# A decoder layer's routing stage: mixing, shared gate/up and down from rounded parts, a ring of three normed tiles, and the first expert parts made there

## The chip, the core and the metric

The kernel runs on one core of a Trainium2 chip. The metric is device time in microseconds (us); less is better.

## What is computed

One layer of a hybrid decoder, for 1,104 tokens (16 meta, 1,024 prompt, 64 sample) of 1,024 features, all in float32. Two branches (latent attention and a gated recurrence) are gated, summed and mixed; then come a norm, a mixture of experts with a shared expert, and a second norm:

```
mix = (sigmoid(gA) * (A @ W_brA) + sigmoid(gB) * (B @ W_brB)) @ W_out
x   = LN1(alpha*x + mix)
x   = LN2(alpha*x + MoE(x))
MoE(x) = sum over the 8 best of 64 experts of gate_e * swiglu_e(x) + shared swiglu(x)
swiglu(x) = (silu(x @ w_gate) * (x @ w_up)) @ w_down          (inner width 256)
```

The 8 experts of a token are those with the largest sigmoid(x @ router_w) + bias.

## The kernel before

It runs in stages on all engines: attention, recurrence, merge (the gated sum, `stage_merge`), routing (`stage_route`), experts (`stage_experts`) and the last norm (`stage_out`). Each engine has its own list of instructions, in program order; semaphores tie the lists together. The token rows are cut into nine tiles of 128 (the last has 80), and for the shared expert into three chunks of 368 columns (CH).

**Two kinds of product.** TensorE multiplies float32 operands as they are (two MATMUL instructions each in the trace), or operands of the type float32r (one each). Where the kernel uses float32r, an operand v is cut into a rounded part hi, which ScalarE makes with a copy, and a low part lo = v - hi, which VectorE makes with a subtraction; a product is then three: hi·hi, hi·lo, lo·hi. Merge and experts work this way throughout.

**The routing stage before** (L1889 to L2318). The list of TensorE runs over i = 0 .. 10: mix(i), turn(i-1), places(i-2), route(i-1).

- mix(i) (L2023) multiplies tile i of the merged rows with W_out into two banks of 512 columns: eight slabs k, of which two from parts (L2039 to L2041) and six as float32 (L2029). Hence 12 float32 products and 12 float32r MATMULs a tile.
- VectorE's norm(i) (L2196) adds alpha·x, takes mean and variance, and scales; the normed tiles x1 stay in memory, each in its own place. ScalarE gives the root (L2158).
- turn(i) (L2044) transposes a normed tile, ScalarE and VectorE copy the halves to xT (L2136), route(i) (L2054) gives its logits, ScalarE the sigmoid (L2164).
- choose(i) (L2214) finds the eight experts of each token on VectorE, places(i) (L2064) counts on TensorE, enter(i) (L2232) makes slots; GpSimd writes them to a table in HBM with eight indirect DMAs a tile (L1998).
- VectorE's order in a round is: part_rows(i+1) (L2183, the low part of the next tile), copy of tile i-1, norm(i), enter(i-2), choose(i-1) (L2255 to L2268).

The shared expert follows: gate and up for two halves f of the inner width, three chunks n, eight slabs k, all float32 (L2077, 96 products), each half for all chunks at once; sigmoid on ScalarE (L2169), two products on VectorE (L2248, L2253). In between VectorE works out the surplus blocks of overfull experts (L2272 to L2294). Then down: nine tiles, two banks, two slabs, all float32 (L2130, 36 products), and VectorE adds alpha·x1 (L2314).

The SyncE queue loads x tile by tile, then w_shared, then stores the normed tiles (L1961), loads the shared down weights (L1959) and five blocks of expert weights (L1964); when the table is complete, 16 of its 32 loads (L1975), ScalarE's queue the other 16 (L2177). SyncE then runs a loop of small loads for the surplus blocks (L1987) and after that stores the nine result tiles (L1990). GpSimd gathers the first two experts' rows (L2015), once VectorE has scaled the indices (quarters, L2305).

**The expert stage** begins with a prelude: rounding and parting of gate and up of expert 0 and 1 and down of expert 0 (L2786 to L2793, L2868 to L2876), in between the transposes of the gathered rows (L2590, L2598), the small products (L2606) and the large ones (L2627); turn_h (L2635) ends the prelude of expert 0. Then a loop over 64 experts runs (L2606, L2627, L2648 on TensorE), with the weights loaded two experts ahead.

Of the kernel before, what the change touches and what calls it, by code (L numbers as in the profile page):

```python
# [26 lines left out]
T = TP + TS  # L27
# [1861 lines left out]
def stage_route(nc, S, I, O):  # L1889
# [26 lines left out]
    x_in, x1_out = [sem("o_x0"), sem("o_x1")], sem("o_out")  # L1916
# [5 lines left out]
    KS = MIX_SPLIT  # L1922
    w_hi, w_lo = S.split.take(KS, DM), S.split.take(KS, DM)
    m_hi, m_lo = S.split.take(2, KS, 128), S.split.take(2, KS, 128)
    w_rounded, w_parted, m_rounded, m_parted = sem("o_whi"), sem("o_wlo"), sem("o_mhi"), sem("o_mlo")
    wd, y = wout[:, 0:2], wout[:, 2:5]
    hT, sg = S.merged[:, 0:2], S.merged[:, 2]
# [18 lines left out]
    def _(sp):  # L1946
        sp.dma_start(wr.rearrange("p k n -> p (k n)"), I["router_w"]).then_inc(w_in, 16)
        for dst, name in ((gb[:, 0], "ln1_g"), (gb[:, 1], "ln1_b"), (bias, "router_bias"), (eoff, "c_eoff"), (pid[:, 0:1], "c_pid"),
                          (token, "c_token"), (before, "c_before"), (evens[0:1], "c_evens")):
            sp.dma_start(dst, I[name]).then_inc(c_in, 16)  # L1950
        for i in range(NT):
# [3 lines left out]
        sp.dma_start(S.w_shared.rearrange("p j k n -> p (j k n)"), I["w_shared"]).then_inc(shared_in, 16)  # L1955
        for i in range(NT):
            if i == NT - 1:
                sp.wait_ge(mix_full, NT)
                sp.dma_start(wd.rearrange("p k n -> p (k n)"), I["w_sh_down"]).then_inc(wd_in, 16)  # L1959
            sp.wait_ge(x1_ready, i + 1)  # L1960
            sp.dma_start(S.x1_dram[128 * i:128 * i + rows(i)], S.x1[i][0:rows(i)]).then_inc(x1_out, 16)  # L1961

        for n, j, name in ((0, 0, "w_exp_gate"), (0, 1, "w_exp_up"), (1, 0, "w_exp_gate"), (1, 1, "w_exp_up"), (0, 2, "w_exp_down")):
            sp.dma_start(X.raw[n][j], I[name][n]).then_inc(X.raw_in[j][n], 16)  # L1964
        slots = S.table.rearrange("(r e) w -> r (e w)", e=EXPERTS)
# [22 lines left out]
        for i in range(NT):  # L1988
            sp.wait_ge(y_ready, i + 1)
            sp.dma_start(S.y_dram[128 * i:128 * i + rows(i)], y[0:rows(i), i % 3]).then_inc(y_out[i % 3], 16)  # L1990
        sp.wait_ge(x1_out, 16 * NT)

    @block.gpsimd
    def _(pool):
# [7 lines left out]
        pool.wait_ge(x1_out, 16 * NT)  # L2002
        pool.wait_ge(full, 4)
# [18 lines left out]
    def _(pe):  # L2022
        def mix(i):  # L2023
# [3 lines left out]
            for c in range(2):  # L2027
                for k in range(KS, KD):
                    pe.matmul(PS[0:r, 2 * (i % 2) + c], S.merged[:, k, 128 * i:128 * i + r], wout[:, k, 512 * c:512 * (c + 1)],  # L2029
                              start=(k == KS), stop=False)  # L2030
            pe.wait_ge(m_parted, i + 1)
            for c in range(2):
                cut = slice(512 * c, 512 * (c + 1))
                for k in range(KS):
                    if i == 0 and c == 0:
                        pe.wait_ge(w_parted, k + 1)
                    hi, lo = m_hi[:, i % 2, k, 0:r], m_lo[:, i % 2, k, 0:r]
                    bank = PS[0:r, 2 * (i % 2) + c]
                    pe.matmul(bank, hi, w_hi[:, k, cut], start=False, stop=False)  # L2039
# [279 lines left out]

class ExpertBuffers:

# [905 lines left out]
```

## Time and profile before

| | |
|---|---|
| Median of 3 runs | 2287.26 us (2286.9 to 2289.33) |
| The profiled execution's own time | 2296.65 us |
| Its span | 2294.5 us |
| Mean granted TensorE clock over the span | 0.953 of full speed |
| Busy: TensorE, VectorE, ScalarE, GpSimd | 91%, 61%, 45%, 36% |
| Routing stage, first to last instruction | 1084.3 to 1329.1 us |
| Expert stage begins | 1331.2 us |

The profile is of one execution; starts are us from its span's start. PE is TensorE's matrix products, PEld its weight loads (they overlap the products), DVE VectorE, ACT ScalarE, POOL GpSimd, SP SyncE; SPq and ACTq are the DMA issues of a queue, which aren't counted as busy. Matmuls are pipelined and their ends modelled, so the pace of a run of them is read from starts. A few records of matmuls are missing.

### The profile page before, as it was taken

Reading aid. Unit: us, or ns where it says so; the run is one execution under the profiler, and the core shown is the slowest. Engines: PE = TensorE matmul, PEld = TensorE weight load, DVE = VectorE, ACT = ScalarE, POOL = GpSimd, SP = SyncE. Lnnn points to the kernel's source line nnn. Section 1 sums busy time; section 2 is a strip of 40 time slices with the busy share of each in tenths; the row PEclk is TensorE's granted clock in tenths of the full one; section 3 lists DMA queues with packets and bytes.
Section 4 is the critical chain, followed back from the end, with each engine's and each line's share of the span. In section 5 each row is a group of like instructions: output and inputs, shape, how many; then the busy total and the mean of one; then the engine's idle time right before and its main releaser. Section 6 shows DMA issues by size and latency. Waiting matters only on the chain. (4 is left out here: it accounts for less than half of the span.)

```text
span 2294.5 us, 45433 instructions
## 1 busy us (share of the span) xinstructions
PE 2082.6 (91%) x17456; PEld 1648.3 (72%) x17456; DVE 1393.3 (61%) x2625; ACT 1034.4 (45%) x1648; POOL 820.6 (36%) x932
## 2 busy tenths in 40 slices
PE   7999899899967799999999989999999999999950
PEld 7666566679956699999555557777777777777730
DVE  4678555422077545454575377877877877777616
ACT  3355443322144323333121047667677676676612
POOL 0111221000043000000145237766667767767644
PEclk9999899899978799999999999999999999999985
DMA  4000234321010445443125169999999999999984
GB/s 160 14 1 1 104 140 155 97 65 46 1 56 3 137 162 190 143 151 95 46 65 196 39 237 317 334 310 315 342 314 319 341 324 324 329 323 323 319 284 178
DMA packets 102446, 418.93 MB, mean 183 GB/s; under 512 B 24957, under 2 KB 35338, under 8 KB 72370
## 3 DMA queue, kind: packets, MB, share of 16 engines
q1 hardware_dynamic: 63282, 319.86, 38.4%
q0 software_dynamic: 38512, 96.46, 16.2%
q8 instruction: 75, 1.23, 0.2%
q10 hardware_dynamic: 544, 1.11, 0.1%
q14 instruction: 33, 0.27, 0.0%
HBM read 371.04 MB, written 59.96 MB: 188 GB/s over the span
## 5 line engine op out<-in xcount | busy, mean ns | idle before, releaser
L2627 PE MATMUL banks<-split 128*128 128x512 f32 x1536 | 367.5, 395 | 0.0
L2817 DVE TENSOR_TENSOR split<-mix,split 128x2048 fp32r<-128x2048 f32 x128 | 292.5, 2287 | 115.2 <-ACT split L2728 115.2
L2535 POOL DMA_INDIRECT y_rows<-mix x128 | 325.3, 2541 | 96.7 <-issue 81.1
L2627 PEld LDWEIGHTS banks<-split 128*128 128x128 f32 x1536 | 283.3, 188 | 70.0 <-issue 12.9
L2728 ACT CAST split<-mix 128x2048 fp32r<-128x2048 f32 x128 | 244.0, 1908 | 0.0
L1998 POOL DMA_INDIRECT slot_table<-route x72 | 69.3, 962 | 462.1 <-DVE route L2244 442.6
L1771 PE MATMUL banks<-merge_split 128*128 128x368 f32 x1152 | 203.3, 333 | 5.0 <-DVE merge_split L1836 5.0
L1771 PEld LDWEIGHTS banks<-merge_split 128*128 128x128 f32 x1152 | 197.1, 190 | 5.4 <-DVE merge_split L1836 5.4
L2648 PE MATMUL banks<-split 128*128 128x512 f32 x768 | 186.4, 392 | 4.6 <-DVE split L2817 4.6
L2480 POOL DMA_INDIRECT hq<-x_rows,mix x124 | 143.2, 1155 | 76.1 <-POOL mix L2472 55.2
L2648 PEld LDWEIGHTS banks<-split 128*128 128x128 f32 x768 | 145.3, 189 | 35.0 <-DVE split L2817 4.8
L2471 POOL COPY mix<-mix 128x2 int32 (+1 forms) x126 | 121.4, 964 | 103.1 <-DMA y_rows<-mix 83.6
L2817 DVE TENSOR_TENSOR split<-mla,split 128x2048 fp32r<-128x2048 f32 x64 | 145.9, 2280 | 2.0 <-ACT split L2728 2.0
L2753 ACT COPY mix<-banks 128x512 f32<-128x512 f32 x128 | 75.1, 587 | 117.0 <-PE banks L2648 117.0
L2728 ACT CAST split<-mla 128x2048 fp32r<-128x2048 f32 x64 | 122.7, 1916 | 0.0
L1758 PE MATMUL banks<-merge_split 128*128 128x368 f32 x576 | 106.1, 334 | 8.1 <-DVE merge_split L1836 4.6
L1822 ACT ACTIVATE merge_rest<-banks 128x368 f32<-128x368 f32 x48 | 22.9, 478 | 191.6 <-PE banks L1771 191.6
L1103 PE MATMUL banks<-inputs_split 128*128 128x512 f32 (+1 forms) x432 | 103.3, 402 | 5.4 <-DVE inputs_split L1177 5.3
L2821 DVE TENSOR_TENSOR split<-banks,split 128x512 fp32r<-128x512 f32 x128 | 82.5, 686 | 39.0 <-ACT split L2732 39.0
L1758 PEld LDWEIGHTS banks<-merge_split 128*128 128x128 f32 x576 | 99.1, 191 | 8.8 <-DVE merge_split L1840 4.8
L1103 PEld LDWEIGHTS banks<-inputs_split 128*128 128x128 f32 (+1 forms) x432 | 81.0, 188 | 27.5 <-DVE inputs_split L1177 6.1
L1119 PE MATMUL banks<-inputs_split 128*128 128x368 f32 x576 | 96.8, 330 | 0.0
(414 smaller groups left out, 3951.8 us busy)
## 6 DMA issues: line engine op xcount, KB each, us to landing
mix<-in_w_exp_down SPq DMA_DIRECT2D x70, 1024.0 KB, 7.1
mla<-in_w_exp_gate SPq DMA_DIRECT2D x35, 1024.0 KB
mla<-in_w_exp_up SPq DMA_DIRECT2D x35, 1024.0 KB
mix<-in_w_exp_gate SPq DMA_DIRECT2D x35, 1024.0 KB, 8.0
mix<-in_w_exp_up SPq DMA_DIRECT2D x35, 1024.0 KB, 11.3
raw<-in_w_merge SPq DMA_DIRECT2D x32, 768.0 KB, 4.3
merge_rest<-in_w_merge SPq DMA_DIRECT2D x15, 768.0 KB, 4.2
raw<-in_w_cols SPq DMA_DIRECT2D x11, 512.0 KB, 4.4
```

What stands on the lines that cost most here:

```text
L1103: ins = pe.matmul(PS[0:rows(i), 4 + u % 4], x[a][:, k, 128 * i:128 * i + rows(i)], w[:, p % 4, b, 512 * (k % 2):512 * (k % 2 + 1)], start= ...
L1119: ins = pe.matmul(bank3(g)[:, n], cols[:, a, k], x[b][:, k, CH * n:CH * (n + 1)], start=(k == 0 and j == 0), stop=(k == KD - 1 and j == 2))
L1758: ins = pe.matmul(branch_bank(u), w[u % WR][:, a, GATE + 128 * k:GATE + 128 * (k + 1)], b[:, e, c, k], start=(k == 0 and t == 0), stop=(k ...
L1771: ins = pe.matmul(gate_bank(u), w[u % WR][:, a, 128 * k:128 * (k + 1)], x[:, c, k], start=(k == 0 and t == 0), stop=(k == KD - 1 and t == 2))
L2471: pool.tensor_copy(dst[:, s, 0:2].bitcast(I32), ent_main[:, bass.ds(at, 1)].rearrange("p a w -> p (a w)").bitcast(I32)).then_inc(sem, 1)
L2480: pool.indirect_dma_start(out=dst[:, s], out_offset=None, in_=src, in_offset=bass.IndirectOffsetOnAxis(ap=gi[:, s, 2 * hf:2 * hf + 1].bitc ...
L2535: pool.indirect_dma_start(out=dst, in_=src[:, s], in_offset=None, compute_op=ALU.add, out_offset=bass.IndirectOffsetOnAxis(ap=si[:, s, 2 * ...
L2627: ins = pe.matmul(PS[:, MBANK].rearrange("p (j n) -> p j n", j=2), xr[:, a, k], wr[:, s, GATE:UP + 1, b, DEXP * k:DEXP * (k + 1)], start=( ...
L2648: ins = pe.matmul(PS[:, DBANK[c]], hr[:, a, f], wdr[:, b, at:at + 512], start=(f == 0 and j == 0), stop=(f == 1 and j == 2))
L2728: act.copy(parts(s, j)[:, HI], raw[s][j]).then_inc(rounded[j], 1)
L2817: dve.tensor_tensor(parts(s, j)[:, LO], raw[s][j], parts(s, j)[:, HI].bitcast(F32), ALU.subtract).then_inc(parted[j], 1)
L2821: dve.tensor_tensor(half(xr[:, LO], r), turned(r), half(xr[:, HI], r).bitcast(F32), ALU.subtract).then_inc(xr_parted[r], 1)
```

## The change

All products of the routing stage, but for logits and counts, are made from rounded parts. Rounded parts lie in buffers of their own; the low part is written over the value it came from (merged rows, W_out, w_shared, xT). Only three normed tiles are kept (x1[i] lies in slot i mod 3): each is stored to HBM in its round, norm(i) waits for the store of tile i-3, and for the last step six tiles are loaded back (`tile_back`) while tiles 6 to 8 are still there; the tiles are therefore finished in the order 0, 1, 2, 6, 7, 8, 3, 4, 5. The shared expert goes chunk by chunk, in six units u = 2n + f, each with sigmoid, two products, rounding and parting. ScalarE's queue stores the result tiles and, between these, rounds gate and up of expert 0 and gate of expert 1 (`FIRST_PARTS`); VectorE makes their low parts. That work is gone from the expert stage's prelude, in which the small rows are transposed first. SyncE loads w_shared behind the first two x tiles, and gate and up of expert 1 only after the last gate/up product. The diff, cut to its core:

```diff
+    def tile_back(eng, p):
+
+        i = SEQ_OUT[p]
+        if p >= 6:
+            eng.wait_ge(y_out[p % 3], 16)
+        else:
+            eng.wait_ge(x1_out[i % 3], 16 * (i // 3 + 1))
+        eng.dma_start(y[p][0:rows(i)], S.x1_dram[128 * i:128 * i + rows(i)]).then_inc(back[p % 3], 16)
...
+        def store_x1(i):
+            sp.wait_ge(x1_ready, i + 1)
+            sp.dma_start(S.x1_dram[128 * i:128 * i + rows(i)], S.x1[i][0:rows(i)]).then_inc(x1_out[i % 3], 16)
+
...
-            sp.dma_start(S.x1_dram[128 * i:128 * i + rows(i)], S.x1[i][0:rows(i)]).then_inc(x1_out, 16)
-
-        for n, j, name in ((0, 0, "w_exp_gate"), (0, 1, "w_exp_up"), (1, 0, "w_exp_gate"), (1, 1, "w_exp_up"), (0, 2, "w_exp_down")):
+            if i == 1:
+                sp.dma_start(S.w_shared.rearrange("p j k n -> p (j k n)"), I["w_shared"]).then_inc(shared_in, 16)
+            if i >= 2:
+                store_x1(i - 2)
...
+        sp.wait_ge(mix_full, NT)
...
+        def expert_in(n, j, name):
             sp.dma_start(X.raw[n][j], I[name][n]).then_inc(X.raw_in[j][n], 16)
+
...
+        sp.wait_ge(full, 4 * NCH)
+        expert_in(1, 0, "w_exp_gate")
+        expert_in(1, 1, "w_exp_up")
...
-            for c in range(2):
-                for k in range(KS, KD):
-                    pe.matmul(PS[0:r, 2 * (i % 2) + c], S.merged[:, k, 128 * i:128 * i + r], wout[:, k, 512 * c:512 * (c + 1)],
...
+            for k in range(KD):
+                if i == 0:
+                    pe.wait_ge(w_parted, k + 1)
+                for c in range(2):
+                    cut = slice(512 * c, 512 * (c + 1))
+                    hi, lo = m_hi[:, i % 2, k, 0:r], merged_parts[:, k, 128 * i:128 * i + r]
+                    out = PS[0:r, 2 * (i % 2) + c]
+                    pe.matmul(out, hi, w_hi[:, k, cut], start=(k == 0), stop=False)
+                    pe.matmul(out, hi, w_lo[:, k, cut], start=False, stop=False)
+                    ins = pe.matmul(out, lo, w_hi[:, k, cut], start=False, stop=(k == KD - 1))
             ins.then_inc(mix_full, 1)
 
...
+        def shared(n, g):
+
             f, j = g // 2, g % 2
+            if g == 0:
+                pe.wait_ge(x_parted, n + 1)
+            if n == 0:
+                pe.wait_ge(ws_parted, g + 1)
+                pe.wait_ge(sum_ready, NT - 1 if g < 2 else NT)
+            elif j == 0:
+                pe.wait_ge(gate_free, 2 * (n - 1) + f + 1)
+            else:
...
-                                start=(k == 0), stop=(k == KD - 1))
-            if n == NCH - 1:
-                ins.then_inc(full, 1)
+                hi, lo = ws_hi[g][:, k], ws_lo[:, j, k, 128 * f:128 * (f + 1)]
+                pe.matmul(bank(g), hi, x_hi[n][:, k], start=(k == 0), stop=False)
...
+                for g in range(4):
+                    shared(0, g)
...
+                shared(1, 0)
+                shared(1, 1)
...
+        shared(1, 2)
+        shared(1, 3)
+        shared(2, 0)
+        shared(2, 1)
...
+        shared(2, 2)
+        shared(2, 3)
+        pe.wait_ge(wd_parted, 1)
+        pe.wait_ge(h_parted, 4)
+        for p, i in enumerate(SEQ_OUT):
...
+            if p == 0:
+                pe.wait_ge(blocks_ready, 1)
+            if p == 2:
+                pe.wait_ge(h_ready, 5)
+            if p == 3:
+                pe.wait_ge(h_parted, 6)
+            if p >= 4:
+                pe.wait_ge(y_ready, p - 3)
...
+                    pe.matmul(out, hi, wd_hi[:, f, cut], start=(f == 0), stop=False)
+                    pe.matmul(out, hi, wd_lo[:, f, cut], start=False, stop=False)
+                    ins = pe.matmul(out, lo, wd_hi[:, f, cut], start=False, stop=(f == 1))
...
+        def round_x(n):
+            if n == 0:
+                act.wait_ge(mix_full, 7)
+            if n == 1:
+                act.wait_ge(mix_full, NT)
+            if n == 2:
+                act.wait_ge(full, 4)
+            act.copy(x_hi[n], S.xT[:, :, chunk(n)]).then_inc(x_rounded, 1)
+
+        def shared_unit(u):
+
+            n, f = u // 2, u % 2
+            act.wait_ge(full, 4 * n + 2 * f + 1)
+            if u >= 2:
+                act.wait_ge(h_parted, u - 1)
+            act.activation(h[f], bank(2 * f), ACT.Sigmoid).then_inc(sig_ready, 1)
+            act.wait_ge(h_ready, u + 1)
+            act.copy(hT_hi[:, f, chunk(n)], h[f]).then_inc(h_rounded, 1)
...
                 round_rows(i + 1)
+            if 4 <= i < 8:
+                round_shared(i - 4)
+            if i >= NT - 1:
+                round_x(i - NT + 1)
+            if i == NT:
+                shared_unit(0)
+                shared_unit(1)
             if i:
...
+        shared_unit(2)
+        act.wait_ge(wd_in, 16)
+        act.copy(wd_hi, wd).then_inc(wd_rounded, 1)
+        for u in range(3, 6):
+            shared_unit(u)
...
+        def round_first(e, j):
+            act.wait_ge(X.raw_in[j][e], 16)
+            act.copy(X.wr[:, e, j, 0], X.raw[e][j]).then_inc(X.rounded[j], 1)
+
+        for p, i in enumerate(SEQ_OUT):
+            act.wait_ge(y_ready, p + 1)
+            act.dma_start(S.y_dram[128 * i:128 * i + rows(i)], y[p][0:rows(i)]).then_inc(y_out[3 if 3 <= p < 6 else p % 3], 16)
+            if p in (1, 3, 5):
+                round_first(*FIRST_PARTS[p // 2])
+            if 2 <= p < 5:
+                tile_back(act, p + 4)
...
             dve.wait_ge(m_rounded, i + 1)
-            dve.tensor_tensor(m_lo[:, i % 2, :, 0:rows(i)], mixed(i), m_hi[:, i % 2, :, 0:rows(i)].bitcast(F32), ALU.subtract).then_inc(m_parted, 1)
...
+            dve.tensor_tensor(merged_parts[:, :, 128 * i:128 * i + rows(i)], mixed(i), m_hi[:, i % 2, :, 0:rows(i)].bitcast(F32), ALU.subtract).then_inc(m_parted, 1)
...
+            if i >= 3:
+                dve.wait_ge(x1_out[i % 3], 16 * (i // 3))
...
+        def shared_hidden(u):
+
+            n, f = u // 2, u % 2
+            dve.wait_ge(sig_ready, u + 1)
+            dve.tensor_tensor(h[f], h[f], bank(2 * f), ALU.mult).then_inc(gate_free, 1)
+            dve.wait_ge(gate_free, u + 1)
+            dve.wait_ge(full, 4 * n + 2 * f + 2)
+            dve.tensor_tensor(h[f], h[f], bank(2 * f + 1), ALU.mult).then_inc(h_ready, 1)
+            dve.wait_ge(h_rounded, u + 1)
+            dve.tensor_tensor(hT_lo[:, f, chunk(n)], h[f], hT_hi[:, f, chunk(n)].bitcast(F32), ALU.subtract).then_inc(h_parted, 1)
...
+            if i == NT:
+                part_x(1)
+                shared_hidden(0)
+                shared_hidden(1)
...
-                shared_gate(0)
...
+                part_x(2)
...
+            if 4 <= i < 8:
+                part_shared(i - 4)
+            if i == NT - 1:
+                part_x(0)
...
+        shared_hidden(2)
...
-        shared_gate(1)
+        shared_hidden(3)
+        dve.wait_ge(wd_rounded, 1)
+        dve.tensor_tensor(wd_lo, wd, wd_hi.bitcast(F32), ALU.subtract).then_inc(wd_parted, 1)
+        shared_hidden(4)
...
+        shared_hidden(5)
...
+        for p, i in enumerate(SEQ_OUT):
+            r, at = rows(i), (6, 4, 2, 0)[p % 4]
+            if p == 4:
                 quarters()
...
+            dve.wait_ge(row_full, p + 1)
+            if not 3 <= p < 6:
+                dve.wait_ge(back[p % 3], 16 * (p // 6 + 1))
+            else:
+                dve.wait_ge(x1_out[i % 3], 16 * (NT // 3))
+            dve.scalar_tensor_tensor(y[p][0:r], y[p][0:r], ALPHA, PS[0:r, at:at + 2].rearrange("p b c -> p (b c)"),
...
                                      ALU.mult, ALU.add).then_inc(y_ready, 1)
+            if p in (2, 5, 7):
+                part_weights(*FIRST_PARTS[(2, 5, 7).index(p)])
...
 
-        first_turns(0)
+        turn_rest(0, 0)
+        turn(0, 0, 0, first=True)
+        turn(0, 0, 1, first=True)
         gate_up(0, 0, first=True)
         first_turns(1)
...
             act.copy(spare[:, j:j + 1], S.ident[:, 0:1]).then_inc(part_copied, 1)
-        round_weights(0, 0, GATE)
         round_half(0, 0, 0)
         round_half(0, 0, 1)
-        round_weights(0, 0, UP)
         sigmoid_rest(0, 0)
-        round_weights(1, 0, GATE)
         round_weights(1, 0, UP)
         round_weights(0, 0, DOWN)
```

## Rows read from the trace of the kernel before

**Rows 1.** Windows: length, busy us (count) of PE, PEld, DVE, ACT, POOL; granted clock; DMA; GB/s

```profile
1084.00:1232.00 148.00, 141.74 (x545) 82.79 (x546) 94.37 (x392) 31.69 (x49) 45.72 (x48) 1.00 0.27 90
1232.00:1297.00 65.00, 62.98 (x247) 39.32 (x247) 33.26 (x197) 4.54 (x7) 25.29 (x28) 1.00 0.25 92
1297.00:1328.00 31.00, 30.81 (x72) 12.98 (x70) 10.58 (x13) 0.00 (x0) 5.85 (x14) 1.00 0.48 169
```

**Rows 2.** Timeline of PE, one tile of mixing: start, us, line, operation, [idle before <- releaser]

```profile
1097.45 10.46 PE L2029 MATMUL banks<-mix 128*128 128x512 f32 x24
...
1107.98 0.39 PE L2040 MATMUL banks<-mix_split 128*128 128x512 f32 x1
...
1110.52 1.03 PE L2051 MATMUL banks<-base,raw 128*128 128x128 f32 x8
...
1114.24 10.52 PE L2029 MATMUL banks<-mix 128*128 128x512 f32 x24
```

**Rows 3.** Timeline of VectorE, end of one tile's round and start of the next

```profile
1157.75 0.43 DVE L2185 TENSOR_TENSOR mix_split<-mix,mix_split 128x256 fp32r<-128x256 f32 x1
1161.99 0.69 DVE L2136 COPY route<-banks 128x512 f32<-128x512 f32 x1 [3.81 <-PE banks L2051]
```

**Rows 4.** Windows: 100 us of the loop over the experts

```profile
1552.00:1652.00 100.00, 99.63 (x958) 78.92 (x949) 79.94 (x93) 69.34 (x92) 70.42 (x74) 1.00 0.99 330
```

**Rows 5.** Timeline of PE, 368 columns: float32r in the merge stage, float32 in gate/up

```profile
1066.63 12.15 PE L1771 MATMUL banks<-merge_split 128*128 128x368 f32 x72
...
1244.30 20.01 PE L2077 MATMUL banks<-route,hq 128*128 128x368 f32 x64
```

**Rows 6.** Groups by line and shape: busy us, mean ns of one | idle before

```profile
L2148 ACT CAST mix_split<-mix 128x1024 fp32r<-128x1024 f32 x2 | 2.0, 1042 | 5.0 <-PEq L3052 5.0
...
L2189 DVE TENSOR_TENSOR mix_split<-mix,mix_split 128x1024 fp32r<-128x1024 f32 x2 | 2.4, 1222 | 1.4 <-ACT mix_split L2148 1.4
...
L2728 ACT CAST split<-mla 128x2048 fp32r<-128x2048 f32 x2 | 3.8, 1901 | 0.0
...
L2817 DVE TENSOR_TENSOR split<-mla,split 128x2048 fp32r<-128x2048 f32 x2 | 4.6, 2288 | 2.0 <-ACT split L2728 2.0
```

**Rows 7.** Timeline of PE after the loop, behind a pause

```profile
2182.81 4.57 PE L2648 MATMUL banks<-split 128*128 128x512 f32 x12 [4.64 <-DVE split L2817]
```

**Rows 8.** Windows: the stretch behind that pause

```profile
2182.80:2187.40 4.60, 4.59 (x16) 3.47 (x20) 0.00 (x0) 0.59 (x1) 3.21 (x2) 0.63 0.41 51
```

**Rows 9.** Timelines of PE, VectorE and the queues of ScalarE and SyncE around the last step

```profile
1228.22 0.35 SPq L1959 DMA_DIRECT2D mix<-in_w_sh_down  x1
...
1279.93 12.38 ACTq L2177 DMA_DIRECT2D mix<-slot_table  x16
...
1294.78 21.00 SPq L1987 DMA_DIRECT2D mix<-slot_table  x24
...
1296.67 31.14 PE L2130 MATMUL banks<-mix 128*128 128x512 f32 x72 [1.56 <-DVE mix L2253]
...
1327.85 1.22 DVE L2314 SCALAR_TENSOR_TENSOR mix<-route,banks 80x1024 f32<-80x1024 f32 x1 [2.21 <-PE banks L2130]
```

**Rows 10.** Timeline of VectorE: last tile entered, then the surplus blocks, first and last instruction

```profile
1265.64 0.21 DVE L2235 SCALAR_TENSOR_TENSOR route<-banks,route 80x64 f32<-80x64 f32 x1
...
1268.58 0.21 DVE L2272 TENSOR_SCALAR route<-banks 128x64 f32<-128x64 f32 x1
...
1279.61 0.14 DVE L2294 CAST base<-route 1x1 int32<-1x1 f32 x1
```

**Rows 11.** Timeline of PE in the prelude of the expert stage

```profile
1331.26 0.63 PE L2590 MATMUL banks<-base,hq 128*128 128x128 f32 x4 [3.45 <-PEq L3044]
...
1336.13 3.64 PE L2606 MATMUL banks<-mla,mix 128*32 128x128 f32 x64 [3.58 <-DVE mix L2825]
1339.70 5.75 PE L2627 MATMUL banks<-split 128*128 128x512 f32 x24
...
1349.82 0.61 PE L2635 MATMUL banks<-base,mix 128*128 128x128 f32 x2 [3.28 <-DVE mix L2841]
```

More of the change, by code:

```diff
@@ L1987, in _ @@
                     sp.dma_start(dst, src).then_inc(X.mini_in, 16)
[L1988 to L1991, printed above, removed]
+        for j in range(3):
+            sp.wait_ge(x1_out[j], 16 * (NT // 3))
     @block.gpsimd
@@ L2001, in _ @@
         pool.wait_ge(scattered[1], 16 * TOPK * (NT // 2))
-        pool.wait_ge(x1_out, 16 * NT)
-        pool.wait_ge(full, 4)
+        for j in range(3):
+            pool.wait_ge(x1_out[j], 16 * (NT // 3))
+        pool.wait_ge(full, 4 * NCH)
         for n in range(2):
@@ L2358, in __init__ @@
         self.ent_in, self.gi_ready = S.keep("e_en"), S.keep("e_gi")
+        self.rounded, self.parted = ([S.keep(f"e_{n}{j}") for j in range(3)] for n in ("hi", "lo"))
+        self.wdr, self.xr, self.hr = S.expert_split.take(2, 2 * DM), S.expert_split.take(2, KD, MAIN), S.expert_split.take(2, 2, MAIN)
+        self.wr = S.expert_split.take(2, 2, 2, 2 * DM)
         self.x1_quarters = S.x1_dram.rearrange("t (q c) -> (t q) c", q=4)
         self.y_quarters = S.y_dram.rearrange("t (q c) -> (t q) c", q=4)
-        self.stored = [S.keep(f"d_yo{j}") for j in range(3)]
+        self.stored = [S.keep(f"d_yo{j}") for j in range(4)]
 def stage_experts(nc, S, I, O):
@@ L2377, in stage_experts @@
     si_ready, passed = sem("e_si"), sem("e_ps")
-    rounded, parted = ([sem(f"e_{n}{j}") for j in range(3)] for n in ("hi", "lo"))
+    rounded, parted = X.rounded, X.parted
     xr_full, xr_rounded, xr_parted = sem("e_xrf"), sem("e_xrh"), [sem("e_xrl0"), sem("e_xrl1")]
@@ L2550, in body @@
                 scatter(s, it, n, first)
-        for j in range(3):
-            pool.wait_ge(X.stored[j], 16 * 3)
+        for j in range(4):
+            pool.wait_ge(X.stored[j], 16 * (2 if j < 3 else 3))
         pool.sem_inc(y_free[0], 1)
@@ L2867, in _ @@
         dve.memset(h_rest[2 * REST:128], 0.0)
-        part_weights(0, 0, GATE)
         copy_rest(0, 0)
@@ L3117, in build @@
         S.shut(4)
-        S.split = S.space("mix_split", MIX_SPLIT * (2 * DM + 4 * 128), F32R)
-        a = S.arena = S.space("route")
-        S.xT = a.take(KD, T)
-        x1 = a.take(NT - 3, DM)
-        S.x1 = [S.raw[:, DM * i:DM * (i + 1)] if i < 3 else x1[:, i - 3] for i in range(NT)]
+        S.expert_split = S.space("split", SPLIT, F32R)
+        S.shut(4)
+        S.split = S.space("mix_split", KD * (DM + 2 * 128), F32R)
+        S.xT_parts = S.space("turned_parts", KD * T, F32R)
+        S.shut(5)
+        S.xT = S.space("turned", KD * T).take(KD, T)
+        S.arena = S.space("route")
+        S.x1 = [S.raw[:, DM * (i % 3):DM * (i % 3 + 1)] for i in range(NT)]
         S.x_pair, S.gain_bias = (mla[:, 2 * DM * j:2 * DM * (j + 1)].rearrange("p (a n) -> p a n", a=2) for j in range(2))
```

158 lines of the change are left out of this document (73 added, 85 removed).

## The prediction

> **What bounds the kernel now.** I read the windows by stage first, then the timeline of each engine, then the groups by shape. In all three parts of the routing stage PE is the bound: it is busy 141.7 of 148 us in mixing, 63.0 of 65 in gate/up, 30.8 of 31 in down, at full clock (2.4 GHz), with VectorE at 94, 33 and 13 [rows 1]. One tile of mixing takes 16.79 us on PE (start to start): 13.07 for products, the rest for transposes, logits and their handover [rows 2]. VectorE has 3.81 us of a round to spare, waiting for PE's transposes [rows 3]. So PE time saved counts until VectorE's slack is gone. In the last step VectorE and the queues have most of the time free. The expert loop is held by PE, with DMA beside it at 0.99 [rows 4].
>
> **Price of a product.** Of the 13.07 us, the 12 rounded MATMULs take 0.231 each (11 lie between 1107.98 and 1110.52) [rows 2], 2.77 in all; the 12 float32 products so cost 10.3/12 = 0.858 us. Three rounded ones cost 0.693: 0.165 less. At 368 columns, 64 float32 instructions in 20.0 us make 0.625 a product, 72 rounded ones in 12.15 make 0.506 for three [rows 5]: 0.119 less. The Trainium skill, "FP8 and Floating Point Precision" (TensorE Precision Notes), counts true float32 as four passes of the array. By that, 144 products of 512 columns at 0.231 a pass would give back 33 us (an estimate from that page); the trace has two instructions, together dearer than three passes by less, and gives 24. The sum goes by the rows.
>
> **Mixing.** A tile has 48 rounded MATMULs, 11.09 us, so a period of 14.81 instead of 16.79. Eight tiles: -15.8 us. The first tile is worse. PE needs slab 0 of W_out and the tile in parts first: a cast of 1.04, then two subtractions of 1.22 [rows 6], so 3.5 us after the start. The other seven subtractions come every 1.2 us, PE uses a slab in 1.39, so they hide. Its end is at 3.5 + 11.1 = 14.6 against 13.1, and the pause before it, 1.5 us now, grows to 5. After a pause of 4.64 us twelve such MATMULs took 4.57 instead of 2.77 [rows 7], at a granted clock of 0.63 [rows 8], part of the stretch at 1.2 GHz: I add 1.8. Together +3.3.
>
> VectorE's round is 16.79 - 3.81 = 12.98; its part of the merged tile grows from 0.43 to 1.22 [rows 3, 6], so 13.77, a slack of 1.04 against 14.81. In rounds 4 to 7 a part of w_shared (again 1.22) is added: 0.2 over, four times. In round 8 the tile's part is gone, but part_x(0) comes, 128x2944: by the slope between 1,024 and 2,048 elements [rows 6], 1.04 ns each, 3.2 us; 15.8 in all, 1.0 over. Together +1.8. ScalarE's casts (1.04 a tile more or less) hide, as it waits most of a round. The new wait for the store of tile i-3 hides too: that store is issued right behind norm(i-3), three rounds earlier. On SyncE's queue a store now stands before each x load, but that load is wanted two rounds later. **Mixing: -10.7.**
>
> **Gate/up.** 96 products: -11.5. The last tile's copy now stands behind unit 1 on both engines, and PE has nothing else to do: some 2 us after product group 4 instead of the 1 us of before, so +1.0. The 1.6 us that PE waited before down [rows 9] go, since the first tiles need only old units: -1.6. What comes next: VectorE enters the last tile (2.9), finishes unit 2 (2.3, an estimate from two products, a subtraction and a handover), does the surplus chain (11.2) [rows 10] and then frees the gate bank for the tenth of twelve groups. I count this ready at 29.5 us after group 4, PE wanting it at 29.8. It hides, barely; if VectorE is late there, each us costs one. **Gate/up: -12.1.**
>
> **Down.** PE drops from 31.1 [rows 9] to 36 x 0.693 = 25. But ScalarE now stores the results and rounds expert weights, and all of that is queued behind its 16 table loads, which it can only issue once unit 5 is done, 1.1 us into down. They took 12.4 us [rows 9], before in a time when nobody waited for ScalarE. VectorE stands after the third tile in part_weights, waiting for the first cast; PE's tiles from the eighth on wait for VectorE. So the end is a chain: 1.1 + 12.4 + two stores 0.7 + cast 1.9 [rows 6], then on VectorE three parts at 2.29 [rows 6] and six tiles at 1.22 [rows 9], 14.2, then indices and handovers, some 1.3 (an estimate): 31.6 after the last gate/up group. Before, first product to last tile took 32.4 [rows 9]. **Down: -0.8**; the saving of PE is lost here. Bounds: an issue can cost 0.35 [rows 9], 16 then 5.6 instead of 12.4; the chain ends at 25, but SyncE's surplus loop (21.0 [rows 9], starting some 4 us after the last group, an estimate) ends at about 26 and bounds it. I take 12.4, the row of the very same loads. GpSimd's gathers come after VectorE's indices, near 21 us, and I count them landed before the next stage starts. The six tiles loaded back are asked for long before VectorE is free.
>
> **Prelude of the experts.** Three casts and three parts are gone. Before, turn_h comes 18.6 us after the first transpose [rows 11]. New: transposes 1.3, small products 3.6 (the row is at the lower clock, and stays so), large ones 5.6 [rows 11]: 10.5. VectorE has still two parts to make behind the small products, with two casts before them: 4.9 + 0.6 + 1.9 + 2 x 2.3 plus the two last steps of h, 0.9: 13.0. **Prelude: -5.6.** The loop starts as much earlier, and so do its loads, apart from some 2 us.
>
> **Sum.** -10.7 - 12.1 - 0.8 - 5.6 = -29.2 us, against the profiled execution's 2296.65: 2267.4. That execution lies 9.4 us above the median of the runs shown, 2287.26; on the median's scale 2258.
>
> **Rivals.**
> 1. Queues cheaper than their rows: table loads at 0.35, no clock loss, no VectorE overrun. Then down ends with SyncE's loop (-5.1), and 1.8 + 1.8 more are saved: about 2249. For it: ScalarE's loads ran beside SyncE's 16, now they run alone. Against: that they slow each other, no row shows.
> 2. VectorE is the bound. With 0.5 us more than counted in each of eight rounds, beyond the slack (strided, in-place operands; the nearest row is contiguous), and 4 us late in the surplus chain, and 5 more in the chain of down, 13 to 14 are lost: 2272. For it: three places where its slack is 1 us or less. Against: its prices are rows of the same operations.
> 3. Slower: PE's pauses for VectorE keep it at 1.2 GHz in mixing. The 432 rounded MATMULs then take about twice 0.231, 0.2 more each. From some 145 of them at the lower clock all 29 us are gone; half of mixing makes +43, so 2301. Against: pauses of about 1 us a tile are there now at full clock [rows 1], a fall shows only behind a longer one [rows 7, 8]. The Trainium skill, "TensorE: Matmul & The Clock Gate" (A second HAM failure mode: psum-queue depth-cycling), says that short pauses between groups that cycle through PSUM banks can make the clock swing. By that rule this case would be likelier; mixing alternates two pairs of banks already, and its windows here are at 1.00.
> 4. The loop gives the lead back. DMA is at 0.99 there [rows 4]; if transfers, not PE, set its pace and its stalls fall worse, the lead shrinks towards nothing: 2287. Against: PE is busy 99.6 of 100 us, and the loads start earlier too.
>
> **Chances and range.** Forecast 0.51, rival 1 0.15, rival 2 0.21, rival 3 0.07, rival 4 0.06. Faster by over 0.2% (4.6 us, about what can be told from no change): the first three, 0.87; within 0.2%: 0.06; slower 0.07. The forecast's own bounds are the 5 us of the issue price one way and VectorE's overruns the other; the range takes in rival 1 and nearly all of rival 2: 2246 to 2274.
>
> **What would show it.** Right: a period near 14.8 us in mixing with VectorE idle under 1 us; the first gate/up product near 1221; first down product near 1274; ScalarE's 16 loads after the last unit, VectorE idle for 6 us or so after the third tile of down, routing's end near 1305; turn_h 13 us behind the first transpose. Wrong: a granted clock under 1 in mixing, PE waiting for the gate bank behind the surplus chain, or a down step that ends with PE.

## The result and the profile after

The changed kernel takes 2278.72 us (median of six runs, 2271.84 to 2286.48) against 2288.19 for the kernel before (six runs, 2286.26 to 2296.35): ratio 0.995, 95% interval 0.9932 to 0.9968, so 7 to 16 us are gained. The forecast had 29. The profiled execution has a span of 2273.5 us, 21 us under the 2294.5 of the one before, but 4.7 us of that lie ahead of the change: merge, which was not touched, ends at 1078.04 instead of 1082.78. So each part is compared by its own length: mixing from the end of merge's products to the first gate/up product, gate/up to the first down product, down to PE's first transpose of the experts, prelude to the first turned h.

| us | mixing | gate/up | down | prelude | sum |
|---|---|---|---|---|---|
| before | 148.99 | 64.90 | 34.59 | 18.56 | 267.04 |
| after | 137.78 | 60.90 | 41.34 | 13.67 | 253.69 |
| difference | -11.2 | -4.0 | +6.8 | -4.9 | -13.4 |
| predicted | -10.7 | -12.1 | -0.8 | -5.6 | -29.2 |

The -13.4 lies inside the measured interval. Two steps of four are off, both by about 8 us. PE's timeline of the changed kernel gives the marks:

```profile
1073.88 4.16 PE L1758 MATMUL banks<-merge_split 128*128 128x368 f32 x24
1083.09 0.77 PE L2069 MATMUL banks<-mix_split 128*128 128x512 f32 x1 [5.05 <-DVE mix_parts L2282]
...
1109.49 1.97 PE L2091 MATMUL banks<-route,turned 128*128 128x64 f32 x16 [0.88 <-DVE turned L2183]
...
1124.27 1.97 PE L2091 MATMUL banks<-route,turned 128*128 128x64 f32 x16 [0.80 <-ACT turned L2183]
...
1214.05 1.97 PE L2091 MATMUL banks<-route,turned 128*128 128x64 f32 x16 [1.58 <-issue]
1215.82 0.41 PE L2118 MATMUL banks<-mix_parts 128*128 128x368 f32 x1
...
1239.23 2.37 PE L2091 MATMUL banks<-route,turned 128*80 128x64 f32 x16 [6.32 <-ACT turned L2183]
...
1276.72 0.39 PE L2176 MATMUL banks<-mix_split 128*128 128x512 f32 x1
...
1318.06 0.66 PE L2733 MATMUL banks<-base,hq 128*128 128x128 f32 x2 [16.15 <-PEq L3175]
...
1331.73 0.44 PE L2770 MATMUL banks<-base,mix 128*128 128x128 f32 x2 [1.09 <-DVE mix L2975]
```

A tile of mixing now takes 14.78 us (1109.49 to 1124.27), 16.79 before [rows 2]. The two places to look at are the pauses of 6.32 us ahead of the last tile's logits and of 16.15 us ahead of the experts. The windows by stage of the same kernel (columns as in [rows 1]) answer to [rows 1]:

```profile
1083.00:1216.00 133.00, 126.00 (x653) 103.73 (x654) 113.09 (x400) 45.85 (x57) 50.52 (x45) 0.98 0.26 93
1216.00:1277.00 61.00, 54.68 (x345) 54.13 (x344) 44.96 (x213) 13.99 (x19) 33.25 (x28) 0.92 0.26 91
1277.00:1308.00 31.00, 24.91 (x108) 19.40 (x106) 18.97 (x18) 6.23 (x4) 11.48 (x16) 0.98 0.74 265
1308.00:1317.00 9.00, 0.00 (x0) 0.00 (x0) 0.00 (x0) 0.00 (x0) 0.08 (x1) 0.50 0.33 122
```

In gate/up PE idles 6 of 61 us and the mean granted clock is 0.92; before it was busy 63 of 65 at 1.00. Down has 0.74 of the DMA engines instead of 0.48. The last window is the oddest: 9 us in which no engine computes.

**Why PE pauses in gate/up.** VectorE's timeline:

```profile
1138.25 0.69 DVE L2183 COPY turned<-banks 128x512 f32<-128x512 f32 x1 [1.04 <-PE banks L2081]
...
1210.12 3.23 DVE L2292 TENSOR_TENSOR turned_parts<-turned,mix_parts 128x2944 fp32r<-128x2944 f32 x1
...
1228.76 0.23 DVE L2333 TENSOR_TENSOR route<-route 128x64 f32<-128x64 f32 x1 [5.21 <-DMA slot_table<-route]
...
1238.65 0.48 DVE L2183 COPY turned<-banks 128x320 f32<-128x320 f32 x1
```

Ahead of choosing for tile 7, VectorE waits 5.21 us until GpSimd's table writes of tile 5 have landed (both tiles use the same half of a double buffer). Behind that wait are queued a low part, two units and the copy of the last tile, which PE needs. GpSimd's timeline, the landing times of its table writes from 1200 to 1232 us, and SyncE's queue:

```profile
1209.46 0.97 POOL L2031 DMA_INDIRECT slot_table<-route  x1 [0.30 <-issue]
1210.73 3.45 POOL L2031 DMA_INDIRECT slot_table<-route  x1 [0.30 <-issue]
1214.49 0.97 POOL L2031 DMA_INDIRECT slot_table<-route  x1 [0.30 <-issue]
...
1220.49 0.97 POOL L2031 DMA_INDIRECT slot_table<-route  x1 [0.30 <-issue]
```

```profile
DMA to landing us min/median/max: 2.1/5.8/9.0
```

```profile
1221.00 0.43 SPq L1992 DMA_DIRECT2D mla<-in_w_exp_gate  x1
1221.47 0.90 SPq L1992 DMA_DIRECT2D mla<-in_w_exp_up  x1
1222.41 0.49 SPq L1992 DMA_DIRECT2D mix<-in_w_exp_down  x1
```

Two things come together. One write takes 3.45 us instead of 0.97: it starts inside VectorE's 3.23 us subtraction (1210.12 to 1213.35) and ends 0.83 us behind it, and the writes queued behind it leave later. (Landing is counted from a write's start; the 9.0 is this write's.) And the 3 MB of the first expert, which SyncE asked for at 1236.9 before, are now asked for at 1221.0, as the last write leaves (1220.49 to 1221.46). That write lands 8.2 us after its start, at 1228.7, and is the one that VectorE waits for; the writes begun at 1208.19 and 1209.46 took 2.1. These loads are not all of it: the write of 1214.49 landed at 1220.6, ahead of them, and took 6.1 us, beside the shared down weights and the stored tiles that SyncE moves from 1211.4 on. The pause costs twice, as the windows show: for 6 us behind it the granted clock is 0.51, the lower of its two levels (1.2 GHz).

```profile
1215.80:1239.20 23.40, 17.11 (x114) 16.96 (x113) 16.17 (x63) 6.32 (x9) 15.38 (x12) 0.91 0.66 236
1239.20:1245.20 6.00, 5.97 (x29) 6.00 (x30) 5.42 (x48) 2.75 (x2) 2.24 (x3) 0.51 0.01 0
```

**Who ends down.** Each engine's last instruction of the routing block is a DRAIN on its queue (duration in ns, then the start in us):

```profile
L3183 POOLq DRAIN  x1: 12646/12646/12646, 1303.7 to 1303.7; - x1
L3183 DVEq DRAIN  x1: 2383/2383/2383, 1304.4 to 1304.4; - x1
L3183 ACTq DRAIN  x1: 158/158/158, 1307.1 to 1307.1; - x1
L3183 SPq DRAIN  x1: 7/7/7, 1309.1 to 1309.1; - x1
```

VectorE is through at 1306.8, ScalarE at 1307.3, SyncE at 1309.1. GpSimd's drain ends at 1303.7 + 12.6 = 1316.4. Its gathers:

```profile
1297.79 1.06 POOL L2049 DMA_INDIRECT hq<-x_rows,mix  x1 [0.83 <-POOL mix L2046]
1299.15 2.85 POOL L2049 DMA_INDIRECT hq<-x_rows,mix  x1 [0.30 <-issue]
1303.33 3.13 POOL L2049 DMA_INDIRECT hq<-x_rows,mix  x1 [0.77 <-POOL mix L2046]
1306.77 1.00 POOL L2049 DMA_INDIRECT hq<-x_rows,mix  x1 [0.30 <-issue]
```

The first begins 21.1 us after the last gate/up group, two are again stretched by VectorE's subtractions, and they land after 6.4 to 8.4 us; in the kernel before it was 3.1 to 4.2. The y stores stood behind ScalarE's table loads (11.8 us from 1277.62) and then all come at once, so the queues are full while the gathers land:

```profile
1276.70:1290.00 13.30, 13.30 (x59) 10.72 (x58) 4.75 (x5) 0.50 (x1) 2.35 (x4) 1.00 0.44 164
1290.00:1300.00 10.00, 10.00 (x45) 7.70 (x44) 7.53 (x9) 3.87 (x3) 2.22 (x4) 1.00 0.89 319
1300.00:1312.00 12.00, 1.91 (x9) 1.24 (x7) 6.70 (x5) 1.86 (x1) 7.00 (x9) 0.77 0.92 329
```

That this bunching is what makes them slow is not shown: where ScalarE's loads are spread (e6 and e10 below), the gathers still land after 7.0 to 9.6 us, at a DMA share of 0.89 to 1.02.

### The profile page after: what moved, and what is told of

It is laid out like the page before. It is cut to its first block and busy times, and to the rows that moved or that the text cites. A ratio compares the mean times of both kernels' runs of the same rounds, so it can differ in the third digit from the quotient of the medians.

```text
span 2273.5 us, 45996 instructions
## 1 busy us (share of the span) xinstructions
PE 2048.6 (90%) x17696; PEld 1687.6 (74%) x17696; DVE 1426.9 (63%) x2653; ACT 1063.3 (47%) x1672; POOL 848.5 (37%) x932
## 5 line engine op out<-in xcount | busy, mean ns | idle before, releaser
L2031 POOL DMA_INDIRECT slot_table<-route x72 | 83.8, 1164 | 436.6 <-DVE route L2357 417.4
L2615 POOL DMA_INDIRECT hq<-x_rows,mix x124 | 152.6, 1230 | 75.9 <-POOL mix L2607 55.1
L2951 DVE TENSOR_TENSOR split<-mla,split 128x2048 fp32r<-128x2048 f32 x62 | 141.3, 2279 | 0.0
```

Source lines behind the costliest of these rows:

```text
L2031: pool.indirect_dma_start(out=S.table, out_offset=bass.IndirectOffsetOnAxis(ap=slot_i[0:rows(i), i % 2, k:k + 1], axis=0), in_=entry[0:row ...
L2615: pool.indirect_dma_start(out=dst[:, s], out_offset=None, in_=src, in_offset=bass.IndirectOffsetOnAxis(ap=gi[:, s, 2 * hf:2 * hf + 1].bitc ...
L2951: dve.tensor_tensor(parts(s, j)[:, LO], raw[s][j], parts(s, j)[:, HI].bitcast(F32), ALU.subtract).then_inc(parted[j], 1)
```

## The experiments

All are edits of the changed kernel, and none leaves work out. Times are compared with the kernel before on the same chip. The lengths are those of the table above, each from one profiled execution; where a part is untouched, they scatter by up to 2 us. By total time only e2, e3 and e10 are clear of the changed kernel's interval (0.9932 to 0.9968); the other readings rest on the lengths. In mixing the scatter is one of clock: e1, e6 and e8 (139.0 to 139.6 us) run at the lower clock around the first gate/up product (last section), and their gate/up is longer for it too.

| | ratio to before, 95% | mixing | gate/up | down | prelude | sum |
|---|---|---|---|---|---|---|
| e1 loads wait | 0.9904 (0.9865 to 0.9944) | 139.00 | 55.95 | 41.25 | 12.73 | 248.93 |
| e2 x in pieces | 0.9881 (0.9831 to 0.9931) | 137.74 | 53.40 | 40.40 | 12.55 | 244.09 |
| e3 quarters early | 0.9878 (0.983 to 0.9927) | 137.68 | 61.14 | 37.19 | 13.78 | 249.79 |
| e4 parts back | 0.9909 (0.988 to 0.9938) | 137.79 | 61.01 | 34.01 | 18.55 | 251.36 |
| e5 copy first | 0.9925 (0.99 to 0.9951) | 137.72 | 56.50 | 41.86 | 13.78 | 249.86 |
| e6 entries spread | 0.9925 (0.9904 to 0.9946) | 139.13 | 60.19 | 35.56 | 13.17 | 248.05 |
| e7 all five | 0.9889 (0.9832 to 0.9946) | 138.00 | 56.97 | 35.31 | 13.43 | 243.71 |
| e8 all five, parts back | 0.9921 (0.9898 to 0.9944) | 139.55 | 58.80 | 32.79 | 18.39 | 249.53 |
| e9 pieces, spread, early | 0.9884 (0.9831 to 0.9937) | 137.47 | 53.87 | 34.63 | 13.34 | 239.31 |
| e10 = e9, expert 1 on ScalarE | 0.9871 (0.9835 to 0.9907) | 137.46 | 53.66 | 32.56 | 12.78 | 236.46 |

**e1.**

```diff
         store_x1(NT - 1)
...
+        sp.wait_ge(scattered[1], 16 * TOPK * 3)
         expert_in(0, 0, "w_exp_gate")
```

> Edit: SyncE waits for tile 5's table writes (the ones VectorE waits for) before it asks for the first expert's 3 MB of weights; nothing else. Lengths in the changed kernel: gate/up 60.9 us (first gate/up product to first down product), down 41.3 us (to PE's first expert transpose). Theory: the 5.2 us that VectorE waits ahead of choosing for tile 7 come from the weight loads, which are issued at 1221 us, just when the last table writes are, and lengthen their landing from 2 to 6-9 us. Then the wait falls below 0.7 us, PE's pause before the last tile's logits from 6.3 to about 1.5 us, the lower clock behind it goes, gate/up is 54 to 56 us, the whole kernel 5 to 6.5 us shorter. Rival: GpSimd itself is late (its eight writes took 13.3 us instead of 10), the loads do nothing: the wait stays near 5 us, time unchanged.

VectorE's wait falls from 5.21 to 0.58 us, the pause to 1.46, gate/up to 55.95: the loads are one cause. SyncE's loads, which now wait for the landing, go out at 1229.97, 3.6 us after the last write began (1226.40), where it was 8.2. One thing missed: the lower clock did not go, it moved. Behind the earlier pause of 1.58 us, which the changed kernel has too, the granted clock is 0.57 in the next 7 us, and so gate/up stops at the upper end of what was expected.

```profile
1219.90:1226.90 7.00, 6.94 (x30) 6.97 (x31) 6.42 (x11) 4.11 (x4) 5.48 (x6) 0.57 1.01 365
```

**e2.**

```diff
-            dve.tensor_tensor(xT_lo[:, :, chunk(n)], S.xT[:, :, chunk(n)], ...
+            for k in range(0, KD, 2):
+                ins = dve.tensor_tensor(xT_lo[:, k:k + 2, chunk(n)], S.xT[:, k:k + 2, chunk(n)], ...
```

> Edit: VectorE's subtraction that makes the low part of the turned tiles (128x2944, 3.23 us, three times) is cut into four of 128x736. Theory: a table write of GpSimd that starts while such a subtraction runs is held until it ends (3.45 us instead of 0.97 at 1210.7, 3.79 at 1231.5, 3.64 at 1244.9); in pieces of about 0.9 us the longest write is under 2 us, and VectorE's 5.2 us wait shrinks by 1.5 to 5 us, against some 0.4 us more per cut subtraction. Rival: the writes are long because of the transfers in the queues at that time: they stay near 3.5 us, and the kernel is 0 to 1 us longer.

VectorE's and GpSimd's timelines, at the place of the 3.45 us write:

```profile
1217.89 3.43 DVE L2293 TENSOR_TENSOR turned_parts<-turned,mix_parts 128x736 fp32r<-128x736 f32 x4
```

```profile
1218.51 1.15 POOL L2031 DMA_INDIRECT slot_table<-route  x1 [0.30 <-issue]
1219.96 1.36 POOL L2031 DMA_INDIRECT slot_table<-route  x1 [0.31 <-issue]
```

Four pieces take 3.43 us, 0.2 more than one; no write from 1217 us on is over 1.60 us, VectorE waits 0.32 us, the pause is 1.50 and gate/up 53.40. Tile 5's last write begins 9.5 us after its first instead of 12.3, and lands 6.3 us later instead of 8.2. So the stretch is the other cause, and either cause taken away is enough: the writes are then landed in time.

**e3.**

```diff
-            if p == 4:
-                quarters()
...
+            if p == 2:
+                quarters()
             if p in (2, 5, 7):
                 part_weights(*FIRST_PARTS[(2, 5, 7).index(p)])
```

> Edit: VectorE makes the indices for GpSimd's gathers ahead of its first expert subtraction in down, not three instructions behind it. Theory: routing ends when GpSimd's last gather has landed (its drain at the end of the block lasts until 1316.4, while VectorE is done at 1306.7, ScalarE at 1307.1, SyncE at 1309.1); the indices come 4.3 us earlier, so the down step falls from 41.3 to about 37 us. Rival: the end is a fixed price of closing the block or of the queues' y stores: 41.3 stays.

Down falls to 37.19, 4.15 less: GpSimd's gathers end the step, not a fixed price. GpSimd's drain still is the last, 35.5 us into down, with SyncE at 34.5.

**e4.**

```diff
-            if p in (1, 3, 5):
-                round_first(*FIRST_PARTS[p // 2])
...
+        round_weights(0, 0, GATE)
```

> Edit: the three expert parts (three casts, three subtractions) go back from down into the prelude of the experts, as in the kernel before; the rest of the change stays. Theory: in down they only lie ahead of GpSimd's indices and stretch its gathers. Without them the down step falls by 6 to 7.5 us, to where SyncE's surplus loop ends it (34 to 35 us), the prelude grows by about 4.9 (13.7 to 18.6): 1 to 2.5 us shorter in all. Rival, the prediction's own view: down ends with VectorE's chain whatever GpSimd does, and is about 30 to 35 us only because that chain is 7 us shorter: then the same lengths, but GpSimd's drain is over before the others are; or the parts were worth their 5 us: 3 to 5 us longer.

Down 34.01, prelude 18.55: the expert parts saved 4.9 us in the prelude and cost 7.3 in down. The four gathers take 1.06, 1.02, 1.01 and 1.00 us here, with no subtraction beside them; the drain ends 1.1 us behind SyncE's:

```profile
L3185 POOLq DRAIN  x1: 12101/12101/12101, 1297.5 to 1297.5; - x1
...
L3185 SPq DRAIN  x1: 7/7/7, 1308.5 to 1308.5; - x1
```

The rival's first form (GpSimd over before the others) does not hold, nor its second.

**e5.**

```diff
             if i == NT:
                 part_x(1)
-                shared_hidden(0)
-                shared_hidden(1)
...
                 copy_back(dve, 1, i - 1, dve.tensor_copy)
+            if i == NT:
+                shared_hidden(0)
+                shared_hidden(1)
```

(and the same on ScalarE)

> Edit: on both engines the copy of the last turned tile stands ahead of the two finished units of gate/up, not behind them; VectorE's wait for the table writes stays. Theory: of PE's 6.3 us pause 1.1 us are the place of the copy by itself and some 4 us come through VectorE's late wait, since part, two units and copy are queued behind it; put first, the copy is done 4.2 us earlier, the pause is about 2 us, the lower clock behind it goes, and gate/up falls from 60.9 to 56 or 57 us. Rival, the prediction's own step: the place of the copy costs 1 us: 60 us.

The pause is 2.00 us, gate/up 56.50. A part of the lower clock stays (0.97 in the 26 us behind), and PE then waits 0.31 and 0.45 us for the end of VectorE's surplus chain and the gate bank.

**e6.**

```diff
             act.wait_ge(full, 4 * n + 2 * f + 1)
...
+            if u == 3:
+                for s in range(2):
+                    act.wait_ge(scattered[s], 16 * TOPK * ((NT + 1 - s) // 2))
+            if u >= 3:
+                entries(u - 3)
             act.wait_ge(h_ready, u + 1)
```

(entries(g) issues four of the 16 loads; the last four behind unit 5; quarters at p == 2, ahead of the third tile)

> Edit: ScalarE issues its 16 table loads in fours, between the steps of units 3 to 5 and behind unit 5, where it waits 10.5, 3.5 and 3.3 us for VectorE, not all behind unit 5; VectorE's indices are made behind the second tile. Theory: the 11.8 us in which ScalarE issues loads hold its y stores back, which then fill the queues from 1290 us on (share 0.89 to 0.92, against 0.44 in the 13 us before), so that GpSimd's gathers, late anyway, land in 6.4 to 8.4 us instead of 3.7. Spread, ScalarE is free some 9 us earlier, the gathers start 10 us earlier, and the down step falls from 41.3 to about 33 us, where SyncE's surplus loop (it ended at 32.0 us of it) or PE and VectorE end it. Rival: the queues themselves are the bound (9.3 MB between 1277 and 1312 us): then 37 us or more stay.

Between the two: 35.56, 5.8 less, of which the early indices alone gave 4.2 in e3. What was said of the landing missed (7.3 to 9.6 us); the gathers now start 11.5 us into down instead of 21.1. GpSimd's drain is over at 1312.4, 1.4 us ahead of SyncE's (1313.8), and what ends down now is SyncE's surplus loop, which here takes 28.5 us instead of the 21.0 of before [rows 9].

**e7 and e8.**

> Edit: the loads behind tile 5's table writes, the subtraction in pieces, the copy first, the loads of the table in fours, the indices early; all in one kernel. Theory: gate/up 52 to 53 us (53.4 with the pieces alone, some of the 1.5 us pause off), down 33 to 35, prelude 12.6: 236 to 239 us from the end of merge to the first turned h, against 253.7 in the changed kernel and 267.0 in the kernel before; 15 to 17 us shorter than the changed kernel, so 1.2% or so under the kernel before. Rival: the parts overlap in the same waits, and gate/up plus down stay above 92 us.

> Edit: the same five edits, and the three expert parts back in the prelude. Theory: with GpSimd's gathers out of the way the parts cost down little, as VectorE waits for PE there, so they are now worth their 5 us: this kernel is 3 to 5 us longer than the one with all five edits (prelude 18 instead of 12.6, down up to 2 us shorter). Rival: down shrinks by as much, as in the experiment with the parts back alone (7.3 us shorter there): equal times.

e7's gate/up missed: 56.97 instead of 52 to 53, and with it the sum, 243.71 instead of 236 to 239; gate/up and down are 92.3 us together, as its rival had it (above 92). With the copy first and nothing late any more, VectorE waits 3.53 us for PE's transposes of the last tile, comes later to its surplus chain, and PE waits for that at 1262.40 (PE's timeline; the window behind it has the lower clock again):

```profile
1262.40 0.48 PE L2157 MATMUL banks<-base,route 128*1 128x128 f32 x2 [2.23 <-DVE route L2416]
```

```profile
1262.40:1267.00 4.60, 4.45 (x18) 3.84 (x19) 1.47 (x6) 0.42 (x2) 0.00 (x0) 0.63 0.04 10
```

This is the wait that the prediction counted as barely hidden. In e8 down and prelude together are 51.2 us against 48.7 in e7: the expert parts in routing are worth some 2.4 us once GpSimd is early, hardly more than the scatter, where 3 to 5 were expected.

**e9 and e10.**

```diff
-        sp.wait_ge(full, 4 * NCH)
-        expert_in(1, 0, "w_exp_gate")
-        expert_in(1, 1, "w_exp_up")
...
         entries(3)
+        for j, name in enumerate(("w_exp_gate", "w_exp_up")):
+            act.dma_start(X.raw[1][j], I[name][1]).then_inc(X.raw_in[j][1], 16)
```

(e10; e9 is e2 and e6 in one)

> Edit: only the subtraction in pieces, ScalarE's table loads in fours and the early indices; the copy of the last tile stays behind the units and SyncE's weight loads stay where they were. Theory: in the kernel with all five edits the copy ahead of the units made VectorE wait 3.5 us for PE's transposes and so ended its surplus chain later; PE then waited 2.2 us for the gate bank and ran 4.6 us at a granted clock of 0.63. Without that edit gate/up is 53 to 54 us as with the pieces alone (53.4), down 35 to 36: 238 to 240 us from the end of merge to the first turned h, 14 us under the changed kernel. Rival: the loads in fours delay unit 3 on ScalarE by themselves and so the gate bank: then gate/up stays at 57.

> Edit: the same, and the second expert's two weight loads are issued by ScalarE behind its table loads, not by SyncE ahead of its surplus loop. Theory: with GpSimd out of the way the down step ends with SyncE's loop of 24 loads (28 us of it, then 2 us to the next stage), so a start of the loop 1 us earlier gives 1 us: down 34 to 34.5. Rival: the loop's loads are slowed by the full queues, not by the start: 35 to 36 stays.

e9 holds: 239.31 us, gate/up 53.87. It leaves out both the copy in front and the wait of SyncE's loads, so that the copy is what cost e7 its time is read from the waits in e7 and e5, not shown by e9 alone. e10's down is 32.56 us, shorter than the 34 to 34.5 expected: SyncE's loop starts 4.5 us into down instead of 5.7 and takes 25.9 us instead of 26.8, together 2.1, which is no more than the scatter; the 35 to 36 of its rival did not come. e10's sum is 30.6 us under the kernel before, its median 2262.08 against 2296.45 beside it, and its interval lies clear of the changed kernel's. The drains of e10 and SyncE's loop show the bound that is left:

```profile
L3188 POOLq DRAIN  x1: 11119/11119/11119, 1288.9 to 1288.9; - x1
...
L3188 SPq DRAIN  x1: 7/7/7, 1305.0 to 1305.0; - x1
```

```profile
1278.68 25.90 SPq L2019 DMA_DIRECT2D mix<-slot_table  x24
```

Why this loop takes 25 to 29.5 us in these kernels and 21.0 in the kernel before was not tried: fuller queues and ScalarE issuing beside it are both there. It stays open.

## Why the prediction was wrong

- **Price of a product, mixing (-10.7; measured -11.2).** The price and the period are right: 14.78 for 14.81; VectorE idle 1.04 us in the full round without a part of w_shared, as worked out; in round 8 it overran by about the 1 us foreseen, and PE paused 1.58 us. Two small terms were off and nearly cancel: the four overruns of 0.2 us in rounds 4 to 7 do not show (their periods are 14.77 to 14.81), and the first tile, which paused 5.05 us and then ran at the lower clock, cost 3.8 us instead of 3.3 (an estimate: merge's end to the first logits is 31.45 us, 29.65 before, with one tile in it that is 2.0 shorter). Rival 3 did not come: behind the first tile all of mixing has a granted clock of 1.00, with pauses of 0.65 to 0.88 us a tile. The Trainium skill's rule on short pauses between groups ("TensorE: Matmul & The Clock Gate", A second HAM failure mode: psum-queue depth-cycling) so did not act on pauses of that length here. The Trainium skill's count of four passes for true float32 ("FP8 and Floating Point Precision", TensorE Precision Notes), with one float32r MATMUL of 0.231 us taken as a pass, would have made the period 14.02 us (an estimate: 12 products, each 0.231 shorter, 2.77 off 16.79). The rows made it 14.81, and 14.78 was measured; a quarter of the measured float32 product is 0.215 us, so the trace speaks against that price of a pass, not against the count.
- **Gate/up (-12.1; measured -4.0).** The step that failed is "the last tile's copy now stands behind unit 1 ... so +1.0". The place of the copy was seen; that VectorE would come to it 5 us late was not. The prediction followed VectorE's and PE's queues in round 8, but not GpSimd's, nor what SyncE's earlier loads do to writes on their way. The pause was 6.3 us for 2, the lower clock behind it (6 us at half speed) some 3 more: 7.3 of the 8.1 missing. Rid of it, gate/up measures 53.4 to 53.9 against the 52.8 that the forecast makes of 64.90, so the other terms of that step stand, taken together. The surplus chain against PE's tenth group was as close as said: hidden in the changed kernel, exposed in e7. The wait for the table writes was there to be seen: the kernel before has it one tile later, where VectorE waits 8.40 us and PE pauses only 0.47 us ahead of the last tile's logits (the prediction took 1). The writes that it waits for begin from 1240.0 on, behind the first expert's loads (1236.9), and land after 4.7 to 6.0 us; for the tile before the median is 2.1.

```profile
1254.47 0.22 DVE L2220 TENSOR_TENSOR route<-route 80x64 f32<-80x64 f32 x1 [8.40 <-DMA slot_table<-route]
```

- **Down (-0.8; measured +6.8).** The chain through ScalarE's 16 loads (11.8 us for 12.4) and VectorE was right: it ended 30.0 us after the last group, 31.6 predicted. The step that failed is "GpSimd's gathers come after VectorE's indices, near 21 us, and I count them landed before the next stage starts". They started at 21.1, but took 10 us to issue and 6 to 8 to land; the drain ended some 3.2 us behind the last landing, 39.6 us after the last group, and 1.7 us later the next stage began. SyncE's loop, taken at 21.0 with an end at 26, took 27.4 and ended at 31.9: with GpSimd mended, it would have been the bound at once (e6, e10).
- **Prelude (-5.6; measured -4.9).** First turned h 13.67 us after the first transpose, 13.0 predicted.
- **The rivals.** Rival 1's cheap table loads are refuted: 0.74 us each in the changed kernel, 0.69 to 0.94 in fours (e7). Rival 2 comes nearest in size (2272; measured 2278.72) and names the engine that PE waits for in gate/up, but not the reason: VectorE's instructions kept their prices, it stood waiting. Rival 4: from the first turned h to the end it is 944.7 us before and 941.8 after; in the ten experiments it lies between 933 and 949, without a trend with the lead. The loop gives nothing back; it is the scatter of the runs. PE is busy 790.9 of 800 us of it before and 792.3 after (one window of each kernel):

```profile
1352.00:2152.00 800.00, 790.87 (x7838) 625.07 (x7834) 620.77 (x731) 552.53 (x729) 564.12 (x600) 1.00 0.99 322
```

```profile
1336.00:2136.00 800.00, 792.31 (x7869) 625.22 (x7868) 621.52 (x730) 554.57 (x730) 573.85 (x600) 1.00 0.99 323
```

## What to carry to other kernels

When one engine's work is shortened or a load is asked for earlier, follow every engine that shares buffers or queues with it through the same microseconds, the one that "has time" too: here GpSimd's small transfers, which cost nothing before, set the length of two steps of four. A wait that costs nothing before is still a wait: the trace of the kernel before shows one of 8.40 us on the same semaphore, in a place where nobody hung on VectorE. So look up the semaphores behind each moved instruction, and the waits of engines that are not the bound. And GpSimd's part in the end of a block comes some 3 us behind the last landing of what it sent, not with its last instruction.

## What the hardware showed

- **A transfer that GpSimd starts during a VectorE subtraction of two SBUF tiles is held until that ends.** Three table writes of 3.45, 3.79 and 3.64 us each end 0.83 us behind a 3.23 us subtraction, the two gathers of 2.85 and 3.13 us end 0.89 us behind one of 2.28; cut into pieces (e2) or with no subtraction beside them (e4) they take 0.97 to 1.6. Beside a VectorE operation that reads the banks (1213.86, 1.21 us) the write of 1214.49 takes its usual 0.97. One such held row (2.86 us at 1333.78) is in the trace of the kernel before. The Trainium skill, "SBUF — State Buffer" (SBUF: two separate sides), says that VectorE (in its 2-port modes, or with two inputs in SBUF against a GpSimd instruction that reads SBUF) and GpSimd lock a shared pair of ports against each other for a whole instruction, and that GpSimd cannot write the descriptors of its transfers meanwhile. The traces agree with the lock. The end that the Trainium skill gives there (A bandwidth-pool intuition that's wrong), about 115 ns behind VectorE's, is not the one measured here, 0.83 to 0.89 us.
- **GpSimd's drain at the end of a block outlasts the landing of its transfers**: in the changed kernel it takes 12.6 us, with the last instruction at 1308.1; the last gather begins at 1306.8, lands 6.4 us later, and the drain ends 3.2 us behind that. In e3, e4, e6, e9 and e10 the distance is 3.1 to 3.2 us, in the kernel before 4.2. VectorE's, ScalarE's and SyncE's drains end with their last work or at once, with y stores still on the way.
- **The clock can fall behind a pause of 1.6 to 1.8 us, but need not.** Each profiled execution with the change has that pause ahead of gate/up; in three of eleven (e1, e6, e8) the granted clock is 0.53 to 0.57 in the 7 us behind it, in the other eight PE keeps full speed there. So the prediction's reading that a fall shows only behind a longer pause does not hold.
